# Moving work between engines and between slots in the foreign scan of an RWKV-7 encoder block

**Trace summary.** How to read it: one execution, slowest core, us unless ns; L and a number is a source line. 1 busy time by engine, 2 the same in 40 slices (tenths; PEclk the granted TensorE clock), 3 DMA queues, 4 the chain that set the end, 5 groups by cost and what they waited for, 6 DMA issues and landing times. The chain is left out here.

```text
span 1005.6 us, 33111 instructions; the slowest of 8 cores (994.0 to 1005.6 us)
## 1 busy us (share of the span) xinstructions
PE 840.8 (84%) x14872; PEld 672.6 (67%) x14872; DVE 613.2 (61%) x974; ACT 572.8 (57%) x1048; POOL 1.8 (0%) x15
## 2 busy tenths in 40 slices
PE   2559788987978888888888876699887779999996
PEld 2547566866766777777777765578776447777774
DVE  4955537566485575585576675565663666565554
ACT  7756467566656656756765774265442754444442
POOL 0000000000000000000000000000000000000000
PEclk9679889998988989989999978799998979999999
DMA  9980101010010010010000200531020738555631
GB/s 275 324 241 25 42 12 45 3 34 25 3 55 3 3 54 3 13 45 3 13 4 3 86 2 2 175 114 45 3 87 4 200 120 317 201 189 193 217 114 42
DMA packets 20092, 83.93 MB, mean 83 GB/s; under 512 B 3136, under 2 KB 3776, under 8 KB 15600
## 3 DMA queue, kind: packets, MB, share of 16 engines
q1 hardware_dynamic: 19952, 81.82, 24.7%
HBM read 74.42 MB, written 7.39 MB: 81 GB/s over the span
## 5 line engine op out<-in xcount | busy, mean ns | idle before, releaser
L866 PE MATMUL far_proj<-all_hT,far_w_hi 128*128 128x258 f16 x1216 | 226.6, 288 | 15.8 <-DVE far_w_lo L793 9.4
L866 PE MATMUL far_proj<-all_hT,far_w_lo 128*128 128x258 f16 x608 | 173.2, 285 | 0.0
L441 ACT ACTIVATE far_GV<-far_pg 128x512 f16<-128x512 f32 x154 | 84.2, 596 | 125.9 <-PE far_pg L277 125.7
L866 PEld LDWEIGHTS far_proj<-all_hT,far_w_hi 128*128 128x128 f16 x1216 | 113.0, 102 | 43.6 <-DVE far_w_lo L793 9.6
L778 DVE TENSOR_TENSOR far_X<-far_pg,far_maskL 128x512 f16<-128x512 f32 x70 | 48.2, 689 | 104.3 <-PE far_pg L277 104.0
L866 PEld LDWEIGHTS far_proj<-all_hT,far_w_lo 128*128 128x128 f16 x608 | 61.7, 102 | 11.8
L277 PE MATMUL far_pg<-far_X,far_GV 64*64 64x64 f16 x1120 | 31.3, 197 | 35.4 <-DVE far_X L778 35.4
L277 PEld LDWEIGHTS far_pg<-far_X,far_GV 64*64 64x64 f16 x1120 | 23.9, 110 | 51.0 <-issue 51.0
L733 DVE TENSOR_TENSOR far_QX<-all_arrays,far_E 64x512 f32<-64x512 f32 x28 | 19.2, 687 | 57.4 <-ACT far_E L547 56.9
L2076 ACT ACTIVATE ffn_sig<-ffn_g 128x256 f32<-128x256 f32 x22 | 8.4, 383 | 72.3 <-PE ffn_u L2140 72.3
L277 PEld LDWEIGHTS far_pg<-far_GV,far_Nh 64*64 64x64 f16 x1344 | 38.4, 118 | 16.7 <-issue 14.1
(11 more groups left out here) (324 smaller groups left out, 2295.6 us busy)
## 6 DMA issues: line engine op xcount, KB each, us to landing
all_arrays<-w_in SPq DMA_DIRECT2D x23, 512.0 KB, 6.8
n_x<-x SPq DMA_DIRECT2D x16, 512.0 KB, 6.7
all_ffn_st_gu<-w_gu SPq DMA_DIRECT2D x8, 1024.0 KB, 5.1
all_arrays<-w_gu SPq DMA_DIRECT2D x7, 1024.0 KB, 4.9
ffn_st_gu<-w_gu SPq DMA_DIRECT2D x7, 1024.0 KB, 4.9
s_hT<-n_hT SPq DMA_DIRECT2D x6, 1032.0 KB, 8.8
all_hT<-s_hT SPq DMA_DIRECT2D x6, 1032.0 KB, 4.9
all_ffn_st_d<-w_down SPq DMA_DIRECT2D x8, 512.0 KB, 5.7
```

The lines of the kernel that those rows point to most:

```text
L441: nc.scalar.activation(dst, src, ACT.Copy, scale=scale).then_inc(sem, 1)
L866: ins = nc.tensor.matmul(proj[n % 2][:, 0:SEGW], w[:, place, k, :], hT[s % 2][:, h, k, :], start=(k == 0 and t == 0), stop=(k == KT - 1 an ...
```

**Old kernel.**

| | us |
|---|---|
| time, median of 3 runs | 1007.13 (1006.54 to 1063.62) |
| time of the profiled execution | 1007.39 |
| its span, slowest of 8 cores (994.0 to 1005.6) | 1005.6 |
| PE (TensorE) busy | 840.8 (84%) |
| DVE (VectorE) busy | 613.2 (61%) |
| ACT (ScalarE) busy | 572.8 (57%) |
| POOL (GpSimd) busy | 1.8 (0%), 15 instructions |

**Task.**

```python
def _token_shift(p, mu):
    return p + mu * (0.5 * (prev + nxt) - p)
...
kk = _to_heads(k * k_k)
kk = kk / jnp.maximum(jnp.linalg.norm(kk, axis=-1, keepdims=True), NORM_EPS)
...
logit_w = w0 + jnp.tanh(xw) @ w_up
w = jnp.exp(-LOG_DECAY_SCALE * jax.nn.sigmoid(logit_w))
a = jax.nn.sigmoid(a0 + xa @ a_up)
kd = k * (1.0 + (a - 1.0) * k_a)
# the scan, over t:  S = S (diag(w_t) - kk_t^T (a_t kk_t)) + v_t^T kd_t ;  y_t = S r_t
```

**Change tried.** The jobs of each segment get new slots. On VectorE, `decayed` moves from level 2 to level 3, behind that level's mask; `low_n` moves from level 0 to level 1; the first mask of the next step goes ahead of `scores_k`; the decays' sum is split in two halves, and the key scaling, the removal term and the mixed keys stand in slots of their own. On ScalarE, the jobs are split in those ahead of a level's copies and those behind, and the turned copies are spread over levels 0, 1 and 3. On TensorE, the turns of v and b move to level 0, `scores` behind the first product of level 4, and the tile halves are spread anew. GpSimd gets the squares of the scaled keys (two operations a head in place of one on ScalarE) and the mixing operation of the rates (one a head).

```diff
--- before.py
+++ after.py
@@ -335,6 +335,7 @@
         exps, decayed_done, raised_done = sc.sems("exps decayed raised")
@@ -366,11 +367,14 @@
             return 6 * one + SMALL.index((kind, n))
 
         HALVES = [(at + LV * step, gap) for step in range(PER_SEG) for at, gap in
-                  ((0, 0), (0, 1), (1, 0), (2, 0), (3, 0), (4, 0), (4, 1), (5, 0), (5, 1))]
-        RAW_AT = [HALVES[2 * j + 1][0] + 1 for j in range(NS)]
-        SMALL = [("lora", 0), ("lora", 1), ("lora", 2), ("lora", 3), ("norm", 0), ("norm", 1)]
-        LORA_AT, NORM_AT, BACK_AT = (4, 5, 7, 8), 9, 13
-        LAST_SLOT = {s: 13 if s < FAR else 18 for s in range(NSEG)}
+                  ((0, 0), (1, 0), (1, 1), (2, 0), (3, 0), (3, 1), (4, 0), (5, 0), (5, 1))]
+        RAW_AT = [HALVES[2 * j + 1][0] + 1 for j in range(NS - 1)] + [13]
+        SHIFT_AT = (2, 4, 4, 6, 7, 8, 10, 12, 13)
+        SMALL = [("lora", 0), ("lora", 2), ("norm", 0), ("lora", 1), ("lora", 3), ("norm", 1)]
+        LORA_AT, NORM_AT, BACK_AT = (4, 7, 5, 8), (6, 9), 13
+        TANH_AT, SCAN_AT, MIX_AT = 3, (6, 7), 10
+        SPLIT_AT, SPLIT_LO_AT, LOG_AT, ROOT_AT, KEYS_AT = 5, 9, 11, 12, 13
+        LAST_SLOT = {s: KEYS_AT + 1 if s < FAR else 18 for s in range(NSEG)}
 
 
         R_AT = 14
@@ -433,6 +437,28 @@
             nc.gpsimd.memset(E[:, :, :, 0:1], 1.0).then_inc(zeroed, 1)
             nc.gpsimd.memset(halve[:, :], -LN2).then_inc(zeroed, 1)
 
+            def squares(one, h):
+                pool.wait_ge(shifted, NS * one + h + 2)
+                kk = chan[:, h * NPC + K_K:h * NPC + K_K + 1]
+                at = norm_of(one)[:, h, :]
+                nc.gpsimd.tensor_scalar(at, K[:, h, :], kk, None, ALU.mult).then_inc(scaled, 1)
+                pool.wait_ge(scaled, HP * one + h + 1)
+                nc.gpsimd.tensor_tensor(at, at, at, ALU.mult).then_inc(sq_done, 1)
+
+            def mixed_rates(one):
+                pool.wait_ge(sm_read, small_index(one, 3, "lora") + 1)
+                for h in range(HP):
+                    nc.gpsimd.tensor_scalar(dest(F_KD, one)[:, h, :], rate[:, h, :], par[:, one, h, P_KA:P_KA + 1],
+                                            par_rest[:, one, h, P_KA:P_KA + 1], ALU.mult, ALU.add).then_inc(kd_mixed, 1)
+
+            pool.wait_ge(par_in, 32)
+            pool.wait_ge(factors_done, 4)
+            for one in range(NSEG):
+                for h in range(HP):
+                    squares(one, h)
+                mixed_rates(one)
+            mixed_rates(FAR + 1)
+
         @block.scalar
         def _(act):
             own = Chain(act, act_own)
...
-                nc.scalar.activation(sg[:, :, :], sg[:, :, :], ACT.Copy, scale=0.5, bias=0.5).then_inc(sg_done, 1)
-
-            def mixed_rates(one):
-
-                act.wait_ge(sm_read, small_index(one, 3, "lora") + 1)
-                for h in range(HP):
-                    ins = nc.scalar.activation(dest(F_KD, one)[:, h, :], rate[:, h, :], ACT.Identity,
-                                               scale=par[:, one, h, P_KA:P_KA + 1], bias=par_rest[:, one, h, P_KA:P_KA + 1])
-                ins.then_inc(kd_mixed, 1)
-
-            def piece(s, i):
-                if i == NORM_AT and s + 1 < NSET:
-                    split_lora(s + 1)
+            def decay_logits(one, heads):
+
+                act.wait_ge(sm_read, small_index(one, heads.stop - 2, "lora") + 1)
+                nc.scalar.activation(sg[:, heads, :], sg[:, heads, :], ACT.Copy, scale=0.5, bias=0.5).then_inc(sg_done, 1)
+
+            def early(s, i):
                 if s == FAR and R_AT - 2 <= i < R_AT - 2 + HP:
                     split_r(i - R_AT + 2)
-                if i == RAW_AT[0] + 1:
+                if i - 1 in LORA_AT:
+                    rates(s, LORA_AT.index(i - 1))
+                if s == FAR and BACK_AT < i <= BACK_AT + HP:
+                    rates(FAR + 1, i - BACK_AT - 1)
+
+            def late(s, i):
+                if i == SPLIT_AT and s + 1 < NSET:
+                    split_lora(s + 1)
+                if i == TANH_AT:
                     act.wait_ge(shifted, NS * s + 1)
                     own.link(nc.scalar.activation(wa[0:64, :], wa[0:64, :], ACT.Tanh))
                     copy(xwa_hi[:, :], wa[:, :], xwa_hi_done)
-                if i - 1 in RAW_AT[1:1 + HP]:
-                    h = RAW_AT.index(i - 1) - 1
-                    act.wait_ge(shifted, NS * s + h + 2)
-                    nc.scalar.activation(norm_of(s)[:, h, :], K[:, h, :], ACT.Square,
-                                         scale=chan[:, h * NPC + K_K:h * NPC + K_K + 1]).then_inc(sq_done, 1)
-                if i - 1 in LORA_AT:
-                    rates(s, LORA_AT.index(i - 1))
-                if i == LORA_AT[2] + 2:
-                    decay_logits(s)
-                if i == LORA_AT[3] + 2:
-                    mixed_rates(s)
-                if i == NORM_AT + 3:
+                if i - 1 == LORA_AT[0]:
+                    decay_logits(s, slice(0, 2))
+                if i - 1 == LORA_AT[2]:
+                    decay_logits(s, slice(2, 4))
+                if i == LOG_AT:
                     act.wait_ge(floored, 2 * s + 2)
-                    own.inc(nc.scalar.activation(norm_of(s), norm_of(s), ACT.Ln))
-                if i == NORM_AT + 4:
-                    own.wait(own.n)
+                    nc.scalar.activation(norm_of(s), norm_of(s), ACT.Ln).then_inc(logged, 1)
+                if i == ROOT_AT:
+                    act.wait_ge(logged, s + 1)
                     nc.scalar.activation(norm_of(s), norm_of(s), ACT.Exp, scale=-0.5).then_inc(unit_done, 1)
-                if s == FAR and BACK_AT < i <= BACK_AT + HP:
-                    rates(FAR + 1, i - BACK_AT - 1)
                 if s == FAR and i == BACK_AT + HP + 1:
-                    decay_logits(FAR + 1)
-                    mixed_rates(FAR + 1)
-
-            def beside(slot):
+                    decay_logits(FAR + 1, slice(0, 4))
+
+            def before_level(slot):
                 for s, i in pieces(slot):
-                    piece(s, i)
+                    early(s, i)
+
+            def behind_level(slot):
+                for s, i in pieces(slot):
+                    late(s, i)
 
             def run_x(k, x):
...
@@ -548,12 +566,14 @@
                 nc.scalar.activation(whole(Ei), by_chunk(source(F_CUM, k)), ACT.Exp, scale=DECAY,
                                      bias=halve[:, 0:1]).then_inc(exps, 1)
 
-            def turn_vb(k):
+            def turn_v(k):
                 if k >= 2:
                     act.wait_ge(ss_done, 2 * (k - 2) + 2)
                 act.wait_ge(vb_turned, k + 1)
                 for e, hs in enumerate(HEADS):
                     copy(Z[k % 2][hs, :, 1 - e], ring[0][hs], vt_left)
+
+            def turn_b(k):
                 for e, hs in enumerate(HEADS):
                     copy(KB[k % 2][hs, :, e], ring[1][hs], bt_left)
 
@@ -583,30 +603,37 @@
             for slot in range(AHEAD):
                 if slot + W_AHEAD < NS:
                     split_w(slot + W_AHEAD)
-                beside(slot)
+                before_level(slot)
+                behind_level(slot)
             act.wait_ge(zeroed, N_ZERO)
             decays(0)
             for k in range(NSTEP):
                 more = k + 1 < NSTEP
                 for l in range(LV):
-                    beside(AHEAD + LV * k + l)
+                    slot = AHEAD + LV * k + l
+                    before_level(slot)
                     level(k, l)
                     if l == 0:
+                        behind_level(slot)
                         if k:
                             run_x(k - 1, 0)
+                        turn_v(k)
+                        continue
+                    if k and l == 1:
+                        run_u(k - 1, 0)
                     if l == 1:
-                        if k:
-                            run_u(k - 1, 0)
-                        turn_vb(k)
-                    if l == 2:
-                        turn_k(k)
+                        turn_b(k)
                     if more and l == 2:
                         decays(k + 1)
                     if k and l == 3:
                         run_x(k - 1, 1)
+                    if l == 3:
+                        turn_k(k)
                     if k and l == 4:
                         run_u(k - 1, 1)
-            beside(AHEAD + LV * NSTEP)
+                    behind_level(slot)
+            before_level(AHEAD + LV * NSTEP)
+            behind_level(AHEAD + LV * NSTEP)
             for x in range(2):
                 run_x(NSTEP - 1, x)
                 run_u(NSTEP - 1, x)
@@ -633,17 +660,19 @@
             def flat(t):
                 return t.rearrange("p h t -> p (h t)")
 
-            def decay_sums(one):
-
-                dve.wait_ge(sg_done, one + 1)
+            def decay_sums(one, part):
+
+                dve.wait_ge(sg_done, 2 * one + part + 1)
                 backward = slice(None, None, -1) if one == FAR + 1 else slice(None)
```

(115 more changed lines are left out.)

**Outcome.** Faster: a run takes 7.0% less time than it did.

The kernel after takes 936.1 us (935.04 to 937.46); the ratio to the kernel before is 0.930 (95% interval 0.928 to 0.932).

The account below looks back on a forecast made before the run. TensorE was taken to set the pace of the foreign scan, idling mostly in two waits on VectorE. The sum was 1007 - 30 (mask) - 14 (residual) - 8 (clock) + 8 (new waits) = 963 us, range 944 to 984.

Parts of the forecast that it names:

- The wait for the mask, 30 us: TensorE's wait at level 3 for VectorE's mask: nearly all of 13 x 2.45 us goes, about 30 us.
- The product alone would do it: Moving VectorE's decayed product behind the mask of level 3 was given the whole gain of about 30 us.
- The wait for the residual, two thirds of 7 x 3.0 us = 14 us: TensorE's wait every second step, behind segment jobs at level 5: jobs moved and an earlier first mask save 14 us.
- The clock, 8 us: With fewer gaps, the scan's granted clock of 0.86 rises two or three hundredths, saving 8 us over its matmuls.
- New small waits, 8 us: Jobs that now meet other levels bring small new waits, which add 8 us.
- ScalarE's relief and GpSimd's price, off the path: ScalarE loses about 4.5 us a segment, mostly off the path; GpSimd's results are wanted slots later.
- The way to a slower kernel that was feared: Slow GpSimd operations make norm matmuls block TensorE: 14 waits of 4.5 us, about 1026 us; slower by over 2%: 0.03.

**Why the prediction was wrong.**

The direction was right and the time was not: 963 us with a range of 944 to 984 was forecast, and 936.1 us was measured. The main cause of the gain is the place of one product in VectorE's program. Before, the decayed product of the next step stood ahead of the mask of level 3 and waited there for ScalarE's exponentials, 52.5 us in thirteen steps; TensorE waited 31.9 us for the mask behind it, and ran at the lower clock for a while behind such waits. After the change VectorE waits for the exponentials 1.7 us, and TensorE's wait is gone. The kernel before with this product moved, the scores set behind the first product of level 4 and one projection half moved with them, took 958 us, 49 of the 71 us. With the product put back at level 2 in the kernel after, and ScalarE's copies of the turned keys put back ahead of the exponentials, the time rose from 936 to 993 us. The two waits were named rightly; the forecast was too high mainly because of one term, the clock.

- **The wait for the mask, 30 us.** Right. It was 31.9 us in thirteen steps and it went whole.
- **The product alone would do it.** The sum gave the whole wait to this one move. Alone, it gave 977 us: six steps then had a wait of 2.0 us before the score matmuls, which need the product at the end of level 3, and six waits before a norm's matmuls came to 4.9 us, so only 14.8 us of idle time were won. The other two moves are worth the remaining 19 us.
- **The wait for the residual, two thirds of 7 x 3.0 us = 14 us.** The size came out right by luck. The wait was 14.7 us in the thirteen steps, in six pieces of which one had 0.85 us, and not two thirds of it went but all. The cause given, the crowd of jobs at level 5, is at most a part: with three jobs (2.8 us) put back there, only 4.5 us of wait returned and the time was 941 us. What else made the residual late wasn't isolated. Before, VectorE also held the decays' sum (2.29 us in one piece) at level 4 of the same step, just ahead; that this was the rest is read from the trace, not shown by a run. So of the last 22 us, between the three moves and the whole change, it is known that TensorE's idle time fell by about as much as the residual's wait, 15.8 us, but not which of the moved jobs did it.
- **The clock, 8 us.** This is the step that failed. It was sized as two or three hundredths; the granted clock over thirteen steps went from 0.92 to 0.98, and TensorE's busy time for nearly the same matmuls from 384.4 to 357.3 us, which is 27.1 us, of which 8 us are in the score matmuls close behind the gap and 10 us in the projection matmuls. A run of the kernel before that only filled the gap with unread matmuls shows that the gap does it: clock 0.98, 988 us, 19 us less time with 208 matmuls more. The two levels of the clock are 1.2 and 2.4 GHz, and the rows that should have been read were there: in the kernel before, pairs of projection matmuls took 0.61 us for a while after a gap of 2.51 us, and 0.39 us later, while the granted clock was 0.50 from 392.5 to 394.2 us and 0.97 from 394.2 to 397. The Trainium skill, page "TensorE: Matmul & The Clock Gate", section "HAM oscillation — how this bites in real kernels", describes a kernel that waits in every tile and pays the clock's fall and rise each time instead of once. The trace agrees that it is paid at each gap: the mean clock is 0.92 with the gaps for the mask and for the residual, 0.96 with those for the residual alone, 0.98 with neither, and 0.98 too where the first are filled and the second left. The waits in the page's kernel are put at about 3 to 5 us; here the clock fell behind one of 2.51 us, and the measurement decides. The rows of the kernel before:

```profile
389.78 0.44 PE L277 MATMUL far_pg<-far_X,far_GV 64*64 64x64 f16 x16 [2.51 <-DVE far_X L778]
...
393.15 0.61 PE L866 MATMUL far_proj<-all_hT,far_w_hi 128*128 128x258 f16 x2
...
394.40 0.39 PE L866 MATMUL far_proj<-all_hT,far_w_hi 128*128 128x258 f16 x2
```

- **New small waits, 8 us.** Partly right. The idle time beside the two waits rose from 13.6 to 18.4 us, so by 4.8 us. All in all TensorE's idle time fell by 41.8 us, against 30 + 14 - 8 = 36 us in the sum. Of the 27 us by which the forecast was too high, 19 are the clock, 6 are the idle time, and the rest lies outside the thirteen steps.
- **ScalarE's relief and GpSimd's price, off the path.** Right. With the squares and the mixing operation done by ScalarE again and all else kept, the kernel took 935 us. GpSimd needs 1.42 + 0.63 us on average for a square that ScalarE makes in 0.51 us, and nobody waits for it, since its results are wanted slots later. The way to a slower kernel that was feared, norm matmuls held up by operations of several us, rested on too high a price: no operation of GpSimd's new work took more than 2.1 us on core 0, and no wait of TensorE is put down to it.

**What to carry to other kernels.**

In an in-order stream, look for an instruction that waits long for one engine while another engine's need stands behind it; here 52.5 us of VectorE's idle time named the place. Move it behind what is needed first, and then look where its own reader meets it, which may need moving too. When a gap of TensorE goes, count the slow matmuls behind it as well: here the clock behind the gaps was worth about two thirds as much again as the idle time (27.1 us beside 41.8).

**What the runs showed of the hardware that was not expected.**

A gap of about 2.5 us in each step of some 34 us, with one of about 3 us in every second step, was enough to hold the mean granted clock at 0.92. Matmuls that do nothing useful, put into the first kind of gap, raised it to 0.98 and made the whole kernel 19 us faster.

VectorE was slowed by GpSimd in one group. The pair of decayed products took 1.39 us in a step where GpSimd was idle and 1.65 us where GpSimd worked beside it, and the small copy behind them 0.17 and 0.43 us. VectorE in the first step, then GpSimd in the second:

```profile
345.36 1.39 DVE L770 TENSOR_TENSOR far_QX<-all_arrays,far_E 64x512 f32<-64x512 f32 x2
346.78 0.17 DVE L772 COPY far_lam<-far_E 128x8 f32<-128x8 f32 x1
...
375.36 4.52 POOL L451 TENSOR_SCALAR all_arrays<-all_gate,far_par,far_par_rest 128x256 f32<-128x256 f32 x4 [4.51 <-ACT all_gate L484]
```

With the work back on ScalarE no such product took more than 0.69 us; with GpSimd single ones took up to 0.99 us. The Trainium skill, page "GPSIMD Engine Reference", section "Specifications", says that GpSimd shares its way to the on-chip memory with VectorE and that the two contend when a VectorE instruction reads two inputs there or runs in a two-port mode. The longer product, which reads two inputs, agrees with that; whether the copy, which reads one, ran in such a mode no run here shows; the raised keys (`far_bk`), which read two inputs in the same moments, kept their 1.21 us, so it doesn't strike each one.

A multiplication by a scalar per partition was GpSimd's dearest operation here: 1.42 us on average for 128 x 256 values, against 0.63 us for the product of two tensors of that size.
